# Loading tiles of the expert matrix U by groups of experts over 128 partitions instead of by quadrants of 32 partitions

## The chip, the cores and the metric

The kernel runs on one core of a Trainium2 chip. The metric is the device time of one execution in microseconds (us), the median of several executions. Everything is float32; matrix products run on TensorE as three float32r products of high and low parts.

## What is computed

One layer of a decoder for 512 prompt tokens and 64 sample tokens: normalisation, an input projection, differential attention and a pooling branch, a gated merge, an output projection, and then a channel mixer that picks 16 of 16,384 experts for each token and head. The part that matters here is the mixer:

```python
def peer_block(h, w_q, sub_keys, u, v):
    ...
    experts = jnp.take_along_axis(cidx, top_p, axis=-1)
    gate = jax.nn.softmax(top_s, axis=-1)
    act = jax.nn.gelu(jnp.einsum('nd,nhkd->nhk', h, u[experts]).astype(jnp.float32), approximate=False)
    return jnp.einsum('nhk,nhkd->nd', (gate * act).astype(h.dtype), v[experts])
```

u and v have 16,384 rows of 2,048 numbers, 134 MB each.

## The kernel before

The kernel doesn't gather the chosen rows of u for most tokens. It multiplies all 16,384 rows with 448 of the 576 tokens, 128 experts at a time, takes gelu of every product, stores the result in DRAM, and later multiplies it with a sparse matrix of gates and with v. So the program has a long stage here called the U stage: 128 tiles of U, numbered n, each of 128 experts and 2,048 columns (1 MB). For the other 128 tokens (N_SU) it does gather the chosen rows.

A tile holds four groups e of 32 experts: expert (e, c, n) is row e * 4096 + c * 128 + n of u (`u_tiles`, L355), so within a group, neighbouring experts of a tile lie 1 MB apart in DRAM. The tile has to get onto the chip with partition 32 q + c holding columns 512 q to 512 q + 511 of the experts (e, c), for the four e side by side. VectorE then transposes blocks of 32 by 32 (`turn`, L1745), which puts the contraction dimension on the partitions.

What happens with tile n, and on which engine:

- SP starts two of its four transfers (`load_u`, L650 to L652) once both halves of tile n - 2 are transposed; for the first three tiles (U_SHARED) it starts all four. ScalarE's queue starts the other two (L1189), behind its cast of tile n - 2. The two buffers w_raw take turns.
- VectorE waits for all four transfers (L1743), transposes the tile in two halves into `turned` (L1745).
- ScalarE casts each half to its high part w_hi (L1186), and VectorE subtracts to get the low part w_lo (L1750).
- TensorE runs 48 matmuls of 448 columns (L2403): for each of 16 blocks k, high by high, high by low and low by high. It waits for w_lo of each half.
- ScalarE takes gelu (L1195), and SP stores the result (224 KB, L656).

Between these, VectorE's written order holds the choice of experts (L1760 to L1823) and, from tile 27 on, the 128 dot products of gathered rows (L1832): 8 up to tile 44 and three in two tiles from there to tile 124 (`dots_of`). GpSimd's queue gathers the rows for them (L832, 128 rows of 8 KB in each, a ring of four buffers) and writes the gates into the sparse matrix, 128 numbers of 4 bytes in each of 384 indirect DMAs (`put_gate`, L843).

The V stage follows: it loads v in halves of 512 KB, 128 partitions with 4 KB each (L677), and gathers rows of v on GpSimd's queue.

Of the kernel before, what the change touches and what calls it, by code (L numbers as in the profile page):

```python
# [28 lines left out]
KD = D // P  # L29
# [89 lines left out]
NQ, QR = 4, 32  # L119
# [8 lines left out]
def quadrant(q):  # L128
    return slice(q * QR, (q + 1) * QR)
# [6 lines left out]
def hybrid_step(nc, x_prompt, x_sample, cache_k, cache_v, state_pool, page_table, norm1_g, w_in, b_gate,  # L136
# [4 lines left out]
    with ctx:  # L141
# [28 lines left out]
        w_raw = [r(f"w_raw{s}", [P, KD, P]) for s in range(2)]  # L170
# [184 lines left out]
        u_tiles = peer_u.rearrange("l (e c j) d -> (l c) e j d", c=QR, j=PK)  # L355
# [204 lines left out]
            w, c = tokens(tb), slice(i * D // 2, (i + 1) * D // 2)  # L560
            return x_in[tb][0:w, c], x_stat[0:w, 2 * TB + tb:2 * TB + tb + 1], g_row[0:w, c]

        def u_part(n, s, q):

            dst = w_raw[s][quadrant(q), :, :].rearrange("p k c -> p (k c)").rearrange("p (e d) -> p e d", e=NQ)
            return dst, u_tiles[:, :, n, q * KD * QR:(q + 1) * KD * QR]

        @block.sync
        def _(sp):
# [80 lines left out]
            def load_u(n, s):  # L650
                for q in range(NQ if n < U_SHARED else NQ // 2):
                    sp.dma_start(*u_part(n, s, q)).then_inc(raw_in[s], 16)  # L652
# [272 lines left out]
        def _(act):  # L925
# [255 lines left out]
            def u_high(n, s, first=False):  # L1181
                for i in range(2):
                    act.wait_ge(u_turn, n * 2 + (i + 1))
                    if i == 0 and not first:
                        act.wait_ge(a_done, n - 1)
                    a.copy(w_hi[s][:, 8 * i:8 * i + 8, :], turned[i][:, :, :]).then_inc(u_hi, 1)  # L1186
                    if i == 1 and U_SHARED <= n + 2 < N_U:
                        for quarter in range(NQ // 2, NQ):
                            act.dma_start(*u_part(n + 2, n % 2, quarter)).then_inc(raw_in[n % 2], 16)  # L1189
# [1323 lines left out]
```

## Time and profile before

| | |
|---|---|
| times of three executions | 4154.99, 4157.52 (median), 4165.13 us |
| span of the profiled execution | 4161.2 us |
| PE busy | 4073.5 us, 98% |
| VectorE busy | 2833.5 us, 68% |
| ScalarE busy | 1103.1 us, 27% |
| GpSimd busy | 1398.9 us, 34% |
| bytes moved by DMA | 969.76 MB, mean 233 GB/s |
| mean granted TensorE clock | 0.995 |

The span is measured from the first to the last instruction. The list of times does not say which of them the profiled execution is; only 4165.13 us can hold a span of 4161.2 us, so what lies around the span is some 4 us or the profile is of a further execution. "Busy" PE counts matmuls that overlap one another. DMA share is the mean busy share of the 16 DMA engines of the core; it adds up the times of packets, also where several are under way on one engine at once, and so can pass 1.

### The profile page before, as it was taken

To read this page: it belongs to the slowest core of one execution; us is meant where nothing else is said; L and a number is where in the kernel's file an instruction comes from. 1 tells how busy PE (TensorE), PEld (TensorE's weight loads), DVE (VectorE), ACT (ScalarE), POOL (GpSimd) and SP (SyncE) were. 2 spreads that over 40 slices of the span, in tenths; PEclk is the share of its full clock that TensorE was granted. 3 is DMA by queue.
4 is the path that set the end of the run, shared out by engine and by line. 5 is a ranking of instruction groups with operands and counts; after the bars stand their busy time and mean duration, and the time that the engine had idled before them with its cause. 6 is when DMAs were issued, how large, how long until landed. Compare 5 with 4: busy or idle time off the path is not lost.

```text
span 4161.2 us, 61649 instructions
## 1 busy us (share of the span) xinstructions
PE 4073.5 (98%) x25385; PEld 3642.5 (88%) x25385; DVE 2833.5 (68%) x3874; ACT 1103.1 (27%) x1382; POOL 1398.9 (34%) x1166
## 2 busy tenths in 40 slices
PE   8999999999999999999999999999989999999999
PEld 8999888888899999899999999998867777777777
DVE  4342465442434357798898888888678888888888
ACT  3111352222212122222322222222222222222223
POOL 1112000222000011036577778777034333334320
PEclk9999999999999999999999999999999999999999
DMA  7433228996466545356779999999889999999996
GB/s 207 125 98 109 82 66 210 266 285 209 153 208 201 168 97 117 76 126 134 188 188 282 292 290 299 287 297 284 257 309 350 360 354 353 353 362 346 362 338 235
DMA packets 588393, 969.76 MB, mean 233 GB/s; under 512 B 103617, under 2 KB 399041, under 8 KB 553672
## 3 DMA queue, kind: packets, MB, share of 16 engines
q1 hardware_dynamic: 345344, 415.28, 33.8%
q0 software_dynamic: 134192, 405.57, 30.3%
q10 hardware_dynamic: 108576, 144.97, 12.0%
q8 instruction: 201, 3.29, 0.3%
q14 instruction: 80, 0.66, 0.0%
HBM read 875.20 MB, written 85.95 MB: 231 GB/s over the span
## 4 chain that ended last, share of the span: by engine, by line
PE 83%; DMA 7%; DVE 5%; issue 2%; POOL 1%; ACT 1%; SPq 1%; ACTq 0%; DVEq 0%
PE pair L2055 27%; PE pair L2403 25%; PE pair L2459 24%; DMA k_page<-in_cache_k_dram 4%; PE quad L2055 2%; DMA u_rows<-in_peer_u_dram,e_slot 2%; PE quad L2447 1%; POOL gmat_dram L843 1%; DMA w_raw<-in_peer_u_dram 1%; DVE h_rows L1933 1%; SPq L593 1%; PE quad L2034 1%; DVE v_lo L1913 1%; PE quad L2376 0%; DVE kT_page L1573 0%
## 5 line engine op out<-in xcount | busy, mean ns | idle before, releaser
L2403 PE MATMUL pair<-act_hi,w_hi 128*128 128x448 f32 x2048 | 750.2, 366 | 8.6 <-DVE w_lo L1750 8.6
L2403 PE MATMUL pair<-act_hi,w_lo 128*128 128x448 f32 x2048 | 749.5, 366 | 0.0
L2403 PE MATMUL pair<-act_lo,w_hi 128*128 128x448 f32 x2048 | 749.4, 366 | 0.0
L843 POOL DMA_INDIRECT gmat_dram<-g_val,g_idx x384 | 646.5, 1684 | 267.7 <-DVE g_val L1825 118.6
L2055 PE MATMUL pair<-act_hi,w_hi 128*128 128x288 f32 x3264 | 717.3, 301 | 13.6 <-ACT tmp L1059 5.7
L2055 PE MATMUL pair<-act_hi,w_lo 128*128 128x288 f32 x3264 | 700.8, 296 | 0.0
L2055 PE MATMUL pair<-act_lo,w_hi 128*128 128x288 f32 x3264 | 699.9, 296 | 0.0
L1359 DVE TENSOR_TENSOR w_lo<-w_raw,w_hi 128x2048 fp32r<-128x2048 f32 x102 | 233.2, 2286 | 558.1 <-ACT w_hi L949 558.1
L2459 PE MATMUL pair<-v_hi,wx_hi 128*128 128x512 f32 x1512 | 597.2, 395 | 16.3 <-issue 7.3
L2459 PE MATMUL pair<-v_hi,wx_lo 128*128 128x512 f32 x1512 | 590.5, 391 | 0.0
L2459 PE MATMUL pair<-v_lo,wx_hi 128*128 128x512 f32 x1512 | 589.9, 390 | 0.0
L2055 PEld LDWEIGHTS pair<-act_hi,w_hi 128*128 128x128 f32 x3264 | 524.8, 189 | 52.2 <-issue 46.2
L2055 PEld LDWEIGHTS pair<-act_lo,w_hi 128*128 128x128 f32 x3264 | 527.2, 189 | 0.0
L2055 PEld LDWEIGHTS pair<-act_hi,w_lo 128*128 128x128 f32 x3264 | 527.0, 189 | 0.0
L949 ACT CAST w_hi<-w_raw 128x2048 fp32r<-128x2048 f32 x112 | 213.6, 1907 | 803.2 <-PE pair L2055 706.4
L2403 PEld LDWEIGHTS pair<-act_hi,w_hi 128*128 128x128 f32 x2048 | 384.6, 188 | 42.8 <-issue 7.2
L1248 ACT CAST v_hi<-v_raw 128x1024 fp32r<-128x1024 f32 x252 | 252.5, 1049 | 620.6 <-PE pair L2459 585.8
L2403 PEld LDWEIGHTS pair<-act_lo,w_hi 128*128 128x128 f32 x2048 | 384.7, 188 | 32.5
L2403 PEld LDWEIGHTS pair<-act_hi,w_lo 128*128 128x128 f32 x2048 | 384.6, 188 | 32.5
L1939 DVE TENSOR_TENSOR h_rows<-pair,h_rows 128x512 f32<-128x512 f32 x396 | 272.1, 688 | 166.5 <-PE pair L2459 166.3
L2459 PEld LDWEIGHTS pair<-v_hi,wx_hi 128*128 128x128 f32 x1512 | 284.6, 188 | 115.0 <-issue 40.4
L879 POOL DMA_INDIRECT s_rows<-in_peer_v_dram,e_slot x128 | 125.1, 977 | 713.7 <-DVE h_rows L1933 631.0
(320 smaller groups left out, 5294.8 us busy)
## 6 DMA issues: line engine op xcount, KB each, us to landing
v_raw<-in_peer_v_dram SPq DMA_DIRECT2D x256, 512.0 KB, 7.5
w_raw<-in_peer_u_dram SPq DMA_DIRECT2D x262, 256.0 KB, 6.0
w_raw<-in_peer_u_dram ACTq DMA_DIRECT2D x250, 256.0 KB, 7.4
w_raw<-in_w_in_dram SPq DMA_DIRECT2D x44, 1024.0 KB, 6.4
k_page<-in_cache_k_dram SPq DMA_DIRECT2D x256, 128.0 KB
gelu_dram<-tmp SPq DMA_DIRECT2D x128, 224.0 KB, 10.3
gmat_dram<-zeros SPq DMA_DIRECT2D x48, 512.0 KB, 7.4
a_back<-gelu_dram ACTq DMA_DIRECT2D x128, 192.0 KB, 7.5
```

The source lines that it names most:

```text
L593: sp.dma_start(k_page[n % K_RING][quadrant(q), :].rearrange("p (e x) -> p e x", e=NQ), src).then_inc(page_in[n % K_RING], 16)
L843: pool.indirect_dma_start(out=gmat_cells, out_offset=bass.IndirectOffsetOnAxis(ap=g_idx[:, b, n:n + 1], axis=0), in_=g_val[:, b, n:n + 1], ...
L879: pool.indirect_dma_start(out=s_rows[i % S_RING][:, :], out_offset=None, in_=v_rows, in_offset=bass.IndirectOffsetOnAxis(ap=e_slot[:, i:i ...
L949: a.copy(w_hi[g % 2][:, :, :], w_raw[g % 2][:, :, :]).then_inc(hi_done, 1)
L1248: a.copy(value_parts(n)[0][:, c], v_raw[i % V_RAWS][:, :]).then_inc(v_hid, 1)
L1359: v.tensor_sub(w_lo[g % 2][:, :, :], w_raw[g % 2][:, :, :], w_hi[g % 2][:, :, :].bitcast(F)).then_inc(lo_done, 1)
L1913: v.tensor_sub(lo[:, c], v_raw[i % V_RAWS][:, :], hi[:, c].bitcast(F)).then_inc(v_lod, 1)
L1933: v.scalar_tensor_tensor(h_rows[:, BLOCKS, :], s_rows[i % S_RING][:, :], s_act[:, i:i + 1], h_rows[:, BLOCKS, :], ALU.mult, ALU.add).then_ ...
L1939: v.tensor_add(piece(d), bank(d), piece(d)).then_inc(acc_done, 1)
L2055: op = m_(pair[out][:, hf, 0:TH], w[:, k, :], x[:, k, hf * TH:(hf + 1) * TH], start=(starts and k == ks[0] and i == 0), stop=(ends and k = ...
L2403: op = m_(pair[0][:, n % 2, 0:TU], w[n % 2][:, k, :], x[:, k, 0:TU], start=(k == 0 and i == 0), stop=(k == KD - 1 and i == 2))
L2459: op = m_(bank(d), x[:, tb], w[:, c], start=(start and t == terms[0]), stop=(stop and t == terms[-1]))
```

## The change

Each transfer of a tile now takes one group e, for all four column ranges q: the destination is the e-th run of 512 numbers on all 128 partitions, and the source is 32 rows of U, walked with q outermost, then c. The number of transfers, their queues, their order, their bytes (256 KB each), the pieces of 2 KB (128 in each transfer), the semaphores and every other instruction stay as they are. The tile in w_raw is the same.

```diff
-        def u_part(n, s, q):
-
-            dst = w_raw[s][quadrant(q), :, :].rearrange("p k c -> p (k c)").rearrange("p (e d) -> p e d", e=NQ)
-            return dst, u_tiles[:, :, n, q * KD * QR:(q + 1) * KD * QR]
+        def u_part(n, s, e):
+
+            dst = w_raw[s][:, :, :].rearrange("p k c -> p (k c)").rearrange("p (e d) -> p e d", e=NQ)[:, e, :]
+            return dst, u_tiles[:, e, n, :].rearrange("c (q x) -> q c x", q=NQ)
```

In counts, outermost first: the source was 32 by 4 by 512 and the destination 32 partitions by 4 by 512; now the source is 4 by 32 by 512 and the destination 128 partitions by 512.

## Rows read from the trace of the kernel before

**Rows 1.** Stretches: length, busy time of PE, PEld, DVE, ACT, POOL, clock, DMA share, GB/s
```profile
1739.00:2174.00 435.00, 432.37 (x2205) 396.45 (x2206) 400.56 (x672) 122.09 (x150) 227.85 (x132) 1.00 0.65 155
2174.00:2965.00 791.00, 788.12 (x3875) 727.45 (x3874) 655.75 (x574) 199.28 (x244) 582.86 (x381) 1.00 1.06 287
3100.00:4000.00 900.00, 892.09 (x4090) 690.91 (x4089) 765.43 (x815) 249.41 (x300) 323.53 (x306) 1.00 0.94 355
```

**Rows 2.** Chain that ended last, U stage: start us, us, what
```profile
1909.61 690.70 PE pair L2403 x3408
...
2817.20 188.72 PE pair L2403 x912
3006.88 6.31 DMA v_raw<-in_peer_v_dram
```

**Rows 3.** Timeline of PE: the first instruction after each wait of the U stage
```profile
1739.00 0.44 PE L2403 MATMUL pair<-act_hi,w_hi 128*128 128x448 f32 x1 [3.13 <-DVE w_lo L1750]
1758.87 0.47 PE L2403 MATMUL pair<-act_hi,w_hi 128*128 128x448 f32 x1 [2.63 <-DVE w_lo L1750]
...
2817.20 0.44 PE L2403 MATMUL pair<-act_hi,w_hi 128*128 128x448 f32 x1 [2.88 <-DVE w_lo L1750]
```

**Rows 4.** Waits, 1755 to 3010: who waited for whom, us in total, times, longest
```profile
DVE turned L1745 <- DMA w_raw<-in_peer_u_dram: 59.8, 29, 4.4
DVE u_rows L1832 <- DMA u_rows<-in_peer_u_dram,e_slot: 33.5, 15, 8.7
POOL gmat_dram L843 <- DMA gmat_dram<-g_val,g_idx: 32.1, 6, 7.1
```

**Rows 5.** DMA, 2174 to 2965: queues (packets, MB, share of 16 engines), issues (median landing)
```profile
q0 software_dynamic: 54996, 122.84, 55.1%
q1 hardware_dynamic: 35084, 61.24, 30.4%
q10 hardware_dynamic: 23328, 42.48, 20.0%
...
w_raw<-in_peer_u_dram SPq DMA_DIRECT2D x164, 256.0 KB, 7.2
w_raw<-in_peer_u_dram ACTq DMA_DIRECT2D x162, 256.0 KB, 9.5
gelu_dram<-tmp SPq DMA_DIRECT2D x81, 224.0 KB, 13.0
```

**Rows 6.** DMA of the V stage, 3100 to 4000: queues, and the loads of SP
```profile
q0 software_dynamic: 34015, 173.97, 51.5%
q1 hardware_dynamic: 29035, 105.70, 30.1%
q10 hardware_dynamic: 21747, 39.54, 12.4%
...
v_raw<-in_peer_v_dram SPq DMA_DIRECT2D x203, 512.0 KB, 7.6
```

**Rows 7.** The first eight transfers of U, alone on the DMA engines: timeline, stretch
```profile
1708.77 3.69 SPq L652 DMA_DIRECT2D w_raw<-in_peer_u_dram  x8
...
1709.50:1716.00 6.50, 6.50 (x51) 6.50 (x50) 6.13 (x40) 0.00 (x0) 0.00 (x0) 1.00 0.88 200
```

**Rows 8.** Stretches before and after the first put_gate (L843)
```profile
1740.00:1820.00 80.00, 77.37 (x462) 69.09 (x461) 78.73 (x186) 23.02 (x28) 0.00 (x0) 1.00 0.42 116
1824.00:1980.00 156.00, 156.00 (x765) 142.99 (x764) 141.31 (x221) 42.16 (x54) 103.17 (x57) 1.00 0.63 131
```

**Rows 9.** Instructions by line: duration ns min/median/max, first and last start us
```profile
L652 SPq DMA_DIRECT2D w_raw<-in_peer_u_dram x262: 311/432/1544, 1708.8 to 2963.1; - x131
L1189 ACTq DMA_DIRECT2D w_raw<-in_peer_u_dram x250: 317/373/1474, 1742.6 to 2966.7; - x125
L1745 DVE STREAM_TRANSPOSE turned<-w_raw x256: 1201/1245/1249, 1733.8 to 2982.5; 128x1024 f32<-128x1024 f32 x128
...
L2403 PE MATMUL pair<-act_hi,w_hi x2048: 362/365/472, 1739.0 to 3005.1; 128*128 128x448 f32 x187
```

**Rows 10.** Groups by line, 1758 to 3007: busy us, mean ns | idle before
```profile
L1750 DVE TENSOR_TENSOR w_lo<-turned,w_hi 128x1024 fp32r<-128x1024 f32 x253 | 306.9, 1213 | 77.8 <-ACT w_hi L1186 76.1
L1186 ACT CAST w_hi<-turned 128x1024 fp32r<-128x1024 f32 x251 | 251.1, 1046 | 28.1 <-DVE turned L1745 26.9 <-issue 1.0
L1195 ACT ACTIVATE tmp<-pair 128x448 f32<-128x448 f32 x127 | 69.3, 546 | 881.7 <-PE pair L2403 865.5 <-DMA gelu_dram<-tmp 16.2
```

**Rows 11.** DMA issues of the whole run: KB each, median us to landing
```profile
pool_dram<-tmp POOLq DMA_DIRECT2D x8, 288.0 KB, 2.5
...
out_dram<-in_state_pool_dram POOLq DMA_DIRECT2D x1, 224.0 KB, 6.3
```

**Rows 12.** DMA queues of the whole run: packets, MB, share of 16 engines
```profile
q10 hardware_dynamic: 108576, 144.97, 12.0%
```

## The prediction

> **What bounds the kernel now.** I looked first at the stretches of the U stage [rows 1]: PE is busy for 432.37 of 435 us and 788.12 of 791 us, at a granted clock of 1.00, so TensorE sets the pace there, although the DMA engines have a share of 1.06 in the longer one. The chain of waits says the same: it runs 690.70 us through 3,408 matmuls without leaving PE [rows 2]. At 48 matmuls a tile these are 71 tiles, 9.73 us each. From 1739.0, the first matmul, to about 3006.9, where the chain passes to loads of v, the stage takes 1,268 us. PE's timeline then shows what a faster transfer could give back: three waits of 3.13, 2.63 and 2.88 us [rows 3]. The first two lie at the start, behind VectorE's own work; only the last hangs on DMAs. VectorE does wait for tiles of U, 59.8 us in 29 waits, none over 4.4 us [rows 4], but PE has matmuls in hand meanwhile.
>
> So the loads are hidden, and a better load is worth some 3 us, under the 0.3% (12 us) that a measurement of this kernel can tell from no change. A worse load is hidden only up to 9.73 us a tile. Beyond that the double buffer of w_raw passes every further microsecond on to VectorE's transposes, w_lo and PE, 128 times.
>
> **What the change does to a load.** Instruction counts, bytes, pieces and order stay. Two things differ. The destination now spans 128 partitions. And the shape that is dealt out to the DMA engines differs: outermost counts were 32 and 32, and are now 4 for the source and 128 for the destination.
>
> How a load is dealt out now can be counted. ScalarE's queue holds only loads of U in the second stretch: 162 loads, 23,328 packets [rows 5], which is 144 a load: the 128 pieces and 16 more, one for each engine. The loads of v, with 128 outermost on both sides, come to 29,035 packets for 203, 143 each [rows 6]. Neither 32 nor 128 tells what 4 against 128 does. I take it that shares are cut along the outermost count that both sides have: 16 fits into 32 and 128, but into 4 only 4 does. Then each load goes to four engines, 32 pieces each, and if the choice always starts from the same engine, to the same four from both queues.
>
> The Trainium skill, in "DMA: Bandwidth & Descriptors", section "Why a DMA increments its semaphore by 16 and not by 1", says that the number of engines is the largest one up to 16 that divides the slowest dimension of both patterns, and that transfers from SP and ScalarE take the lowest-numbered ones. By that rule it is four, always the same. No run here shows such a transfer yet. The nearest row is weak: a copy of 8 long rows, 224 KB, landed after 6.3 us where 288 KB of 128 rows took 2.5 us [rows 11].
>
> **What that costs.** One of the four engines has to move, from the first load (1708.8 us) on:
>
> - U: 1 MB a tile, a quarter each, 262,144 B. The price of an engine's time, in rows where queues share engines near their limit: in the V stage queue q1 moved 105.70 MB with 30.1% of 16 engines over 900 us [rows 6], that is 4,334 us and 24.4 GB/s. Per tile 10.74 us, more than PE's 9.73 already; 128 tiles make 1,375 us.
> - Its sixteenth of the stores of gelu: 14,336 B a tile, 0.59 us at the same price, 75 us.
> - Its sixteenth of 128 gathers of 1 MB: 65,536 B. Queue q0, which does such gathers in the V stage, moved 173.97 MB with 51.5%, 23.5 GB/s [rows 6]; 2.79 us each, 357 us.
> - Its sixteenth of 384 puts of gates. Without puts the share is 0.42 at 116 GB/s, with 57 of them 0.63 at 131 [rows 8]; scaled by bytes 0.47 was due, and the excess of 0.16 over 156 us is 24 us, 0.43 us a put. That is at most 164 us for 384, and nothing if they run in the gaps of other packets. I take 80.
>
> Together 1,887 us. That these add up, rather than overlap, I take from the V stage, where three queues make 94% of the engines' time and PE is still fed [rows 6]. The buffers keep the engines busy: when a tile lands, the next is under way, and what lies between a landing and the new load (two transposes of 1.25 us [rows 9], other work of VectorE) is shorter than 10.7 us. Behind the last load some 3 us pass to landing, and 13 us for a transpose, a cast (1.05), a subtraction (1.21) [rows 10] and 48 matmuls. The stage ends at 1708.8 + 1,887 + 16 = 3,612 instead of 3,007: **605 us more**, 4,766 us of span for the profiled 4161.2. The median lies 3.7 us under that span, so 4,762 us.
>
> The price for U is the unknown. From below: nothing is lost, if sixteen engines still share. From above: now a load of U costs more than one of v; on ScalarE's queue 42.48 MB took 20.0% of 791 us by 16 engines [rows 5], 16.8 GB/s, on SP's, with the stores, 15.9, and the first eight loads, with the engines to themselves, reach only 200 GB/s at a share of 0.88 [rows 7]. At 16.2 GB/s the tile costs 16.2 us, and with the full puts the sum is 2,667 us: 1,385 more, 5,543. I take the price of v, since these loads too fill 128 partitions with pieces 1 MB apart, and four engines ask far less than 200 GB/s of the memory together. Downwards, puts free and a third of the gathers hidden give 1,688 us, 406 more, 4,563.
>
> The rest is covered. An issue takes 0.43 us on SP and 0.37 on ScalarE [rows 9]; even at the longest seen, 1.5 us, two a tile hide in SP's waits and in ScalarE's 881.7 us of idle time ahead of gelu [rows 10]. That cover only grows. Gathers and stores land later, but VectorE waits for rows 1.5 times a tile and a ring of four holds 2.7 tiles, over 40 us at the new pace.
>
> **Rivals.**
>
> 1. *Sixteen engines still share a load.* For it: every load in the trace does. Against it: the source has to be cut below its outermost level. The loads would land sooner, as those of v do, 512 KB in 7.6 us [rows 6] against 256 KB in 7.2 and 9.5 [rows 5]. The 2.88 us wait goes and PE stays the bound: 4,152 to 4,158 us, no change. It decides as soon as a tile lands in under 9.73 us. The Trainium skill's "SBUF — State Buffer", section "Door 1: The DMA port swizzle", speaks for this side: 32 partitions reach half of the ports, 128 all of them. The 200 GB/s of the first eight loads agree; it would not show in the time, for PE hides it.
> 2. *Four engines, but not the same for each load.* Four loads of a tile would then cover the sixteen again: 4,157 us, not slower. The packets say nothing on which engines are taken.
> 3. *Four engines, and the dear price, or a lower clock.* U at 16 GB/s as above, 5,543. Or PE, waiting 4 to 6 us a tile, loses its clock: at half of it a tile takes 19.5 us, 2,491 us for 128, which is 5,380. Against it: the waits of 3 us left the clock at 1.00 [rows 1, 3], and a PE at half clock has no more waits.
>
> **Chances.** Four fixed engines at the price of v: 0.77. With the dear price or the clock: 0.09. Sixteen engines: 0.09. Changing fours: 0.05. The first has its own range, 4,563 to 5,150 (half way to the upper bound). The two slower cases hold 0.86, so the range must hold nearly all of them: from 4,560 to 5,350, three quarters of the way to the upper bound, leaving out half of the dear case, the two cases without change and a little of the first. Faster by over 0.3%: 0.01; within: 0.13; slower: 0.86.
>
> **What would show it.** Right: ScalarE's queue with 132 packets a load (some 105,600 in all instead of 108,576 [rows 12]), a mean DMA share in the U stage near 0.46 (U 344, gathers 357, stores 75, puts 80, together 856 us of sixteen engines in 1,873) and some 160 GB/s where 155 and 287 stood; landings of w_raw of 10 to 25 us; VectorE waiting 400 us or more for w_raw, and PE some 600 us for w_lo in L2403; the V stage as before. Wrong: 144 packets a load, landings under 7 us, PE without waits. If the packets are 132 and the landings short, it is rival 2; if waits are long and the sum is not, the price was wrong.

## The result

The changed kernel takes 4786.44 us (median of 4 runs, 4781.87 to 4791.75) against 4159.23 us (4154.99 to 4165.13) of the kernel before in the same comparison: a ratio of 1.1493, with a 95% interval from 1.1468 to 1.1518, **627 us slower**. The prediction was 4,762 us, with a range from 4,560 to 5,350.

### The profile page after: what moved, and what is told of

Read it like the earlier page. It is cut to its first block, busy times and chain, and to the rows that moved or that the text cites. A ratio compares the mean times of both kernels' runs of the same rounds, so it can differ in the third digit from the quotient of the medians.

```text
span 4780.1 us, 61649 instructions
## 1 busy us (share of the span) xinstructions
PE 4229.5 (88%) x25385; PEld 3737.4 (78%) x25385; DVE 2827.9 (59%) x3874; ACT 1110.8 (23%) x1382; POOL 1397.0 (29%) x1166
## 4 chain that ended last, share of the span: by engine, by line
PE 52%; DMA 35%; DVE 9%; issue 1%; SPq 1%; ACT 1%; ACTq 0%; DVEq 0%
DMA w_raw<-in_peer_u_dram 31%; PE pair L2055 25%; PE pair L2459 21%; DVE turned L1745 3%; PE quad L2055 2%; DMA k_page<-in_cache_k_dram 2%; DVE w_lo L1750 2%; PE quad L2447 1%; DMA gelu_dram<-tmp 1%; SPq L652 1%; DVE h_rows L1933 1%; PE quad L2034 1%; DVE v_lo L1913 0%; PE quad L2214 0%; PE quad L2258 0%
## 5 line engine op out<-in xcount | busy, mean ns | idle before, releaser
L2403 PE MATMUL pair<-act_hi,w_hi 128*128 128x448 f32 x2048 | 815.5, 398 | 465.2 <-DVE w_lo L1750 464.6
L2403 PEld LDWEIGHTS pair<-act_hi,w_hi 128*128 128x128 f32 x2048 | 419.0, 205 | 547.8 <-DVE w_lo L1750 458.3
L2403 PE MATMUL pair<-act_lo,w_hi 128*128 128x448 f32 x2048 | 796.6, 389 | 0.0
L2403 PE MATMUL pair<-act_hi,w_lo 128*128 128x448 f32 x2048 | 793.8, 388 | 0.0
L1745 DVE STREAM_TRANSPOSE turned<-w_raw 128x1024 f32<-128x1024 f32 x256 | 318.7, 1245 | 794.6 <-DMA w_raw<-in_peer_u_dram 789.8
L843 POOL DMA_INDIRECT gmat_dram<-g_val,g_idx x384 | 632.1, 1646 | 280.6 <-DVE g_val L1825 121.4
L2055 PEld LDWEIGHTS pair<-act_hi,w_hi 128*128 128x128 f32 x3264 | 526.2, 190 | 50.0 <-issue 43.9
L2055 PEld LDWEIGHTS pair<-act_lo,w_hi 128*128 128x128 f32 x3264 | 528.4, 190 | 0.0
L2055 PEld LDWEIGHTS pair<-act_hi,w_lo 128*128 128x128 f32 x3264 | 528.1, 190 | 0.0
L2403 PEld LDWEIGHTS pair<-act_lo,w_hi 128*128 128x128 f32 x2048 | 419.4, 205 | 37.6
L2403 PEld LDWEIGHTS pair<-act_hi,w_lo 128*128 128x128 f32 x2048 | 416.7, 203 | 40.4
L832 POOL DMA_INDIRECT u_rows<-in_peer_u_dram,e_slot x128 | 185.7, 1451 | 748.6 <-DVE s_act L1832 685.1
L1195 ACT ACTIVATE tmp<-pair 128x448 f32<-128x448 f32 x128 | 69.8, 545 | 1354.3 <-DMA gelu_dram<-tmp 1287.9
## 6 DMA issues: line engine op xcount, KB each, us to landing
gelu_dram<-tmp SPq DMA_DIRECT2D x128, 224.0 KB, 25.7
```

What stands on the lines that cost most here:

```text
L832: pool.indirect_dma_start(out=u_rows[i % U_RING][:, :], out_offset=None, in_=u_rows_dram, in_offset=bass.IndirectOffsetOnAxis(ap=e_slot[:, ...
L843: pool.indirect_dma_start(out=gmat_cells, out_offset=bass.IndirectOffsetOnAxis(ap=g_idx[:, b, n:n + 1], axis=0), in_=g_val[:, b, n:n + 1], ...
L1195: a.activation(tmp[:, n % 2, 0:TU], pair[0][:, n % 2, 0:TU], ACT.Gelu).then_inc(a_gelu, 1)
L1745: v.transpose(turned[i][:, :, :].rearrange("p k (e c) -> p e k c", c=QR), raw[:, :, 8 * i:8 * i + 8, :]).then_inc(u_turn, 1)
L2055: op = m_(pair[out][:, hf, 0:TH], w[:, k, :], x[:, k, hf * TH:(hf + 1) * TH], start=(starts and k == ks[0] and i == 0), stop=(ends and k = ...
L2403: op = m_(pair[0][:, n % 2, 0:TU], w[n % 2][:, k, :], x[:, k, 0:TU], start=(k == 0 and i == 0), stop=(k == KD - 1 and i == 2))
```

## The profile after

The first stretch below is the U stage from its first matmul to its last; the second, from 2174 to 2965, is one of [rows 1]; the third lies in the V stage (columns as in [rows 1]).

```profile
1743.30:3617.70 1874.40, 1412.20 (x6274) 1250.59 (x6275) 1066.56 (x1267) 338.74 (x407) 817.89 (x512) 0.87 0.55 162
2174.00:2965.00 791.00, 564.17 (x2441) 497.98 (x2439) 415.44 (x415) 127.93 (x153) 386.33 (x242) 0.86 0.59 170
...
3700.00:4600.00 900.00, 889.73 (x4080) 687.66 (x4079) 763.83 (x813) 251.17 (x302) 325.41 (x308) 1.00 0.94 356
```

The U stage grew from 1,267 to 1,874 us. In the second stretch PE got through 2,441 matmuls instead of 3,875, at a granted clock of 0.86 instead of 1.00. And the DMA engines, on average, did less: share 0.59 instead of 1.06, 170 GB/s instead of 287. So TensorE waits for data while the sixteen DMA engines together move 0.59 of the bytes that they moved before in the same time. The V stage is what it was.

The waits from 1700 to 3700 (who waited for whom, us in total, times, longest) answer to [rows 4]:

```profile
ACT tmp L1195 <- DMA gelu_dram<-tmp: 1287.9, 109, 18.9
DVE turned L1745 <- DMA w_raw<-in_peer_u_dram: 789.8, 116, 15.0
...
PE pair L2403 <- DVE w_lo L1750: 464.6, 108, 11.2
```

VectorE waits 789.8 us for tiles of U, instead of 59.8; PE waits 464.6 for VectorE. The largest row, ScalarE behind the stores of gelu, is not what sets the pace; run 7 below shows it.

The queues of the whole run (packets, MB, share of 16 engines) show how a load is dealt out:

```profile
q1 hardware_dynamic: 342200, 415.26, 27.2%
q10 hardware_dynamic: 105576, 144.95, 9.1%
```

ScalarE's queue lost 3,000 packets against [rows 12], which is 12 for each of its 250 loads; SP's lost 3,144, 12 for each of 262. A load has 132 packets: its 128 pieces, and 4 more where there were 16.

Of the issues (KB each, median us to landing), the loads of U have no landing in this profile; others do:

```profile
gelu_dram<-tmp SPq DMA_DIRECT2D x128, 224.0 KB, 25.7
...
u_rows<-in_peer_u_dram,e_slot POOLq DMA_INDIRECT x128, 11.1
```

These are medians of the whole run: a store of gelu lands after 25.7 us, where it took 10.3 before, and a gather after 11.1, where it took 17.1. The landing of a load can be read from the timeline only as the time from its issue to the transpose that waits for it. SP issues the loads of one tile at 2533.13, and VectorE, which has waited 11.33 us for them, starts on that tile at 2562.59: 29.5 us, the time of three tiles at the old pace.

## The experiments

Each time is the median of its comparison; the kernel before ran beside each and had medians of 4161.35 us (runs 1, 2, 3 and 5), 4171.41 (4, 6, 7 and 8) and 4169.45 (9 and 10). Ratios are to the kernel before of the same comparison, with a 95% interval. The edits are cut to the lines that matter; `...` marks a cut. Tiles per stretch are matmuls in a stretch divided by 48.

**1. The rows outermost, the destination unchanged.**

```diff
-            return dst, u_tiles[:, e, n, :].rearrange("c (q x) -> q c x", q=NQ)
+            return dst, u_tiles[:, e, n, :].rearrange("c (q x) -> c q x", q=NQ)
```

> Same destination of 128 partitions, same 128 pieces of 2 KB, same queues; the source is walked with the 32 rows outermost and the four column ranges inside, so the outermost counts are 32 and 128 (partition 4c+q then holds what partition 32q+c should, so the products mean nothing). Theory (shares are cut along the outermost count that both sides have): sixteen engines again, 144 packets a load, 108,576 on ScalarE's queue, TensorE is the bound and the time is that of the kernel before, 4,150 to 4,165 us. Rival (loads of 128 partitions, or the pattern that doesn't match in shape, are dear in themselves): 4,700 to 4,800 us as with the change, with VectorE waiting some 800 us for w_raw.

4155.1 us, ratio 0.9978 (0.9964 to 0.9992). ScalarE's queue over the whole run, as in [rows 12]:

```profile
q10 hardware_dynamic: 108576, 144.97, 10.7%
```

And its U stage, in a stretch of [rows 1]:

```profile
2174.00:2965.00 791.00, 791.00 (x3905) 732.98 (x3904) 662.50 (x576) 199.59 (x246) 584.45 (x385) 1.00 0.93 289
```

144 packets a load again, and PE without a wait. One pair of letters in the source's order makes 631 us. So 128 partitions as such are not dear, and neither are unlike shapes on the two sides. On the contrary, these are the better loads: VectorE waits 1.8 us for w_raw in all where it waited 59.8, and the gathers land after 8.0 us where they took 17.5. How much of that the 128 partitions do is not separated here: the source is also walked in whole rows of 8 KB, where the kernel before takes 2 KB from each row in turn. The 0.2% is the most that the change could have brought, and even that is not shown to come from the loads, since run 3, with loads of the old kind, has the same ratio (0.9982).

**2 and 3. Two outermost, and its control.** Eight loads a tile instead of four, each for one group and half of the partitions; and eight loads by quadrants:

```diff
+            e, half = divmod(i, 2)
+            ps = slice(64 * half, 64 * half + 64)
+            dst = w_raw[s][ps, :, :].rearrange("p k c -> p (k c)").rearrange("p (e d) -> p e d", e=NQ)[:, e, :]
+            return dst, u_tiles[:, e, n, :].rearrange("c (q x) -> q c x", q=NQ)[2 * half:2 * half + 2]
...
```

```diff
+            q, part = divmod(i, 2)
+            es = slice(2 * part, 2 * part + 2)
+            dst = w_raw[s][quadrant(q), :, :].rearrange("p k c -> p (k c)").rearrange("p (e d) -> p e d", e=NQ)[:, es, :]
+            return dst, u_tiles[:, es, n, q * KD * QR:(q + 1) * KD * QR]
...
```

> Eight loads a tile of 128 KB, each of one group of experts and half of the partitions: outermost counts 2 and 64. Theory: two engines carry all of U, 21.5 us a tile at 24.4 GB/s an engine, 22.9 at 22.9; 128 tiles make 2,750 to 2,930 us, with the sixteenths of stores, gathers and puts 3,260 to 3,440, and the kernel 6,130 to 6,320 us; 66 packets a load. Rival (it is always four engines, or the round trip of the loads and not the engines sets the pace): 4,750 to 5,000 us.

> Control for the run with two outermost: eight loads a tile of 128 KB too, but by quadrants of 32 partitions as in the kernel before, each of two groups of experts (outermost 32 and 32). Theory: sixteen engines, 80 packets a load (64 pieces and 16), the issues hide, 4,150 to 4,170 us. Rival (the number of loads costs time): four more issues of some 0.4 us a tile on two queues, 4,200 to 4,400 us.

Two outermost: 6055.83 us, ratio 1.4526 (1.4470 to 1.4583), a little under the expected 6,130 to 6,320 and far from the rival. The control: 4158.12 us, ratio 0.9982 (0.9966 to 0.9998); more loads cost nothing here. ScalarE's queue with two outermost:

```profile
q10 hardware_dynamic: 105576, 144.95, 7.1%
```

and in the control:

```profile
q10 hardware_dynamic: 112576, 144.98, 11.7%
```

Without the loads of U the queue has 72,576 packets (108,576 less 250 times 144). So each of the 500 loads has 66 packets in the first, 64 pieces and 2, and 80 in the control, 64 and 16.

**4. Eight outermost.**

```diff
+        u_pairs = peer_u.rearrange("l (e c j t) d -> (l c) e j (t d)", c=QR, j=PK // 2, t=2)
...
-            return dst, u_tiles[:, e, n, :].rearrange("c (q x) -> q c x", q=NQ)
+            two = u_pairs[16 * (n % 2):16 * (n % 2) + 16, e, n // 2, :]
+            return dst, two.rearrange("c (q x) -> q c x", q=2 * NQ)
```

> The source is walked with eight column ranges of two neighbouring rows outermost and 16 such pairs of rows inside; destination, pieces, bytes as with the change (which rows stand in a tile is another, so the products mean nothing). Outermost counts 8 and 128. Theory: eight engines, 136 packets a load (106,576 on ScalarE's queue); U costs them 131,072 B a tile, 5.2 to 5.4 us; hidden up to tile 44, from there with stores, gathers and puts 10.7 to 10.9 us against 9.73: some 80 to 100 us more than before, 4,190 to 4,270 us. Rival (what doesn't divide by sixteen falls to four, or outermost counts don't matter and a source that jumps is dear): 4,700 us or more.

4317.62 us, ratio 1.0370 (1.0337 to 1.0402), 48 us over the expected range. The queue:

```profile
q10 hardware_dynamic: 106576, 144.96, 10.7%
```

That is 136 a load, 128 pieces and 8, as expected. From 2400 to 2800:

```profile
2400.00:2800.00 400.00, 349.59 (x1589) 315.52 (x1587) 266.64 (x230) 83.82 (x100) 258.53 (x166) 0.93 0.88 241
```

That is 12.1 us a tile, 1.2 more than the sum of shares. One wait stands beside this that the sum holds for nothing: in these 400 us VectorE waits 64.9 us, in 17 waits, for gathered rows, and 67.0 us for w_raw. The changed kernel has no wait for rows in its whole stage. How much of the 1.2 us this wait makes is not shown.

**5. Without the gathers.** In `gather_u`'s loop and `dot`:

```diff
-                    if i + U_RING < N_SU:
-                        pool.wait_ge(dot_done, DOT + i + 1)
-                        gather_u(i + U_RING)
+                    pass
...
-                dve.wait_ge(u_row_in[i % U_RING], 16 * (i // U_RING + 1))
+                dve.wait_ge(u_row_in[i % U_RING], 16)
...
```

> The changed kernel without 124 of the 128 gathers of rows of U (the dot products run on what is there, scaled by nothing, so their results are left out). Theory (four engines are full, and the time of their shares adds up): 124 x 2.79 us less, 346 us, some 4,440 us, the bound still the loads. Rival (the pace is set by the round trip of the stores of gelu, for which ScalarE waits 1,288 us, or of the loads): less than 100 us of difference, 4,690 us or more.

4389.98 us, ratio 1.0530 (1.0491 to 1.0570): 396 us less than the changed kernel, 3.2 us for each gather left out instead of 2.79. With the puts done too, only loads of U and stores are left:

```profile
2850.00:3100.00 250.00, 230.64 (x1098) 206.94 (x1097) 180.42 (x159) 56.02 (x67) 0.00 (x0) 0.99 0.31 117
```

1,098 matmuls are 22.9 tiles, 10.93 us each, where the sum has 10.74 + 0.59 = 11.33. Each of the four engines moves 276,480 B in 10.93 us (a quarter of a tile and a sixteenth of a store), 25.3 GB/s. The trace's records of single packets show the four as well: in these 250 us, the 2 KB pieces of both queues together are under way four at a time in 69% of the time, and more than five at a time in under 1%.

**6. Fewer products.** A third of the matmuls of the stage left out of the changed kernel:

```diff
-                    for i, (w, x) in enumerate(((w_hi, act_hi), (w_hi, act_lo), (w_lo, act_hi))):
+                    for i, (w, x) in ((0, (w_hi, act_hi)), (2, (w_lo, act_hi))):
```

> The changed kernel with the product of high weights by low activations left out in the U stage (32 matmuls a tile instead of 48, 6.5 us instead of 9.73 at full clock). Theory (the four engines set the pace of nearly the whole stage): 4,765 to 4,790 us, a few us less at the end of the stage and in its first tiles. Rival (TensorE, with the granted clock down to 0.83, is part of the pace): 2 to 3 us a tile less, 4,400 to 4,600 us.

4783.6 us, ratio 1.1477 (1.1449 to 1.1504): not to be told from the change. So neither TensorE nor its lower clock is in the pace.

**7. Three buffers for gelu.** The stores' landing is 25.7 us after the change (median), 10.3 before:

```diff
+        g_use = [n % 3 if n < 120 else n % 2 for n in range(N_U)]
+
+        def g_buf(n):
+            return g_third[:, :] if g_use[n] == 2 else tmp[:, g_use[n], 0:TU]
...
```

> The changed kernel with three buffers instead of two for gelu's result up to tile 120, so that ScalarE waits for the store of three tiles ago. Theory (ScalarE's 1,288 us of waits for stores fill time in which the loads are under way): 4,770 to 4,790 us, the same. Rival (a store's landing, 27.8 us of the 32 us of two tiles, is in the loop that sets the pace): clearly faster, 4,700 us or less.

4789.69 us, ratio 1.1491 (1.1465 to 1.1518): the same. The wait only changes its name:

```profile
ACT w_hi L1193 <- DVE turned L1753: 901.3, 216, 13.2
DVE turned L1753 <- DMA w_raw<-in_peer_u_dram: 794.0, 108, 15.1
ACT tmp L1203 <- DMA gelu_dram<-tmp: 36.8, 4, 11.4
```

ScalarE's wait for stores falls from 1287.9 to 36.8 us, it waits for the transposes instead, and VectorE's wait for U stays at 794. The longest row of a list of waits was that of an engine with time to spare.

**8. Every other tile by quadrants.**

```diff
+            if n % 2:
+                return dst[quadrant(e)], u_tiles[:, :, n, e * KD * QR:(e + 1) * KD * QR]
+            return dst[:, e, :], u_tiles[:, e, n, :].rearrange("c (q x) -> q c x", q=NQ)
```

> Even tiles are loaded as in the changed kernel, odd tiles by quadrants as in the kernel before. Theory (the shares of the four fullest engines add up, and count only where they pass TensorE's 9.73 us): U costs them 131,072 + 32,768 B a tile, 7.0 us at 23.5 GB/s; with stores 0.6, 7.6 us up to tile 44, hidden; from there with 1.5 gathers and the puts 12 to 12.5 us a tile, 80 tiles: 180 to 220 us more than before, 4,340 to 4,380 us. Rival (what counts is each load's own time, so half of the tiles cost what they cost with the change): half of the 627 us, 4,470 us.

4564.86 us, ratio 1.0943 (1.0914 to 1.0972): worse than both expectations; half of the loads cost more than half of the loss. VectorE's transposes and SP's issues:

```profile
2599.43 1.25 DVE L1747 STREAM_TRANSPOSE turned<-w_raw 128x1024 f32<-128x1024 f32 x1 [11.05 <-DMA w_raw<-in_peer_u_dram]
...
2627.22 1.25 DVE L1747 STREAM_TRANSPOSE turned<-w_raw 128x1024 f32<-128x1024 f32 x1 [11.53 <-DMA w_raw<-in_peer_u_dram]
```
```profile
2603.09 1.15 SPq L654 DMA_DIRECT2D w_raw<-in_peer_u_dram  x2
```

An even tile lands at 2599.4, the next load for its buffer is issued at 2603.1 and lands at 2627.2. In the 3.7 us between no narrow load is under way, since the other buffer holds a wide one. The shares of two tiles make some 24.5 us (U 13.4, stores 1.2, three gathers 8.4, puts 1.5); with 3.7 that is near the 27.8 us between the landings. The sum had taken for granted that the next load is always waiting. That the gap is the cause is so far an argument; run 9 tests it.

**9. Half of every tile by quadrants.** Two loads as with the change, four of 128 KB by quadrants:

```diff
+            if i < 2:
+                return dst[:, i, :], u_tiles[:, i, n, :].rearrange("c (q x) -> q c x", q=NQ)
+            q = i - 2
+            return dst[quadrant(q), 2:4, :], u_tiles[:, 2:4, n, q * KD * QR:(q + 1) * KD * QR]
...
```

> Of every tile, two groups of experts are loaded as with the change (two loads on SP, outermost 4) and the other two by quadrants (four loads of 128 KB on ScalarE's queue, outermost 32): the same bytes for the four engines over two tiles as in the run that alternates tiles (4,565 us), but loads for them are under way in both buffers at once. Theory (alternating tiles left the four engines idle between the landing of an even tile and the issue of the next, 4 to 5 us in 28): that time goes, 12 to 12.9 us a tile from tile 44 on, 4,340 to 4,430 us. Rival (the four engines' price is dearer when both kinds mix): 4,530 to 4,600 us.

4486.1 us, ratio 1.0757 (1.0731 to 1.0784): between the two expectations. It is 79 us less than in run 8, where a gap of 3.7 us in two tiles makes some 150 us over the 80 tiles from tile 44 on; so the gap explains at most part of what run 8 lost. From 2400 to 2800 a tile takes 13.4 us (1,431 matmuls), some 1.2 over the shares, as in run 4. At 3.2 us a gather, as run 5 has it, 0.6 of these are explained. The other half stays open.

**10. The kernel before, with the quadrants sorted differently to the two queues.**

```diff
-        def u_part(n, s, q):
+        def u_part(n, s, i):
+
+            q = (0, 2, 1, 3)[i]
```

> The kernel before, with SP loading quadrants 0 and 2 of each tile and ScalarE's queue 1 and 3, instead of 0, 1 and 2, 3: all else is the same. Theory (loads of U are hidden behind TensorE): 4,150 to 4,165 us, the same within 0.3%, however the landings move. Side question: if quadrants 0 and 1 share what 2 and 3 don't use, SP's and ScalarE's loads get in each other's way less while each queue sends its own two, and landings of 7.2 and 9.5 us in the late stretch fall by 1 us or more; if not, they stay within half a microsecond.

4159.44 us (median of twelve, two of them 4199.83 and 4213.99), ratio 1.0001 (0.9972 to 1.0029): the same, as the theory has it. The side question: landings are 6.9 and 9.0 us instead of 7.2 and 9.5 in the stretch of [rows 5], so by the stated measure the answer is no. Other things moved more, in one profile of each kernel: gathers land after 11.6 us instead of 17.5, VectorE's wait for w_raw falls from 59.8 to 37.1 us, and the first eight loads run at 229 GB/s instead of the 200 of [rows 7].

## Why the prediction came out as it did

**The bound before, and what was to be gained.** Right: run 1 has better loads on all sixteen engines, VectorE hardly waits for them, and the time stays that of the kernel before, within 0.3%.

**How a load is dealt out.** Right, and shown by count: 16, 8, 4 and 2 outermost give 16, 8, 4 and 2 extra packets a load in runs 1, 4, the change and run 2, with the same 128 or 64 pieces of 2 KB. That it is always the same four, for both queues, shows in the number of 2 KB pieces of U that are under way at once from 2174 to 2965: over five in 52% of the time before, in 0.3% after, though both queues have loads under way. With two outermost (2500 to 4500) it is two pieces in 71% of the time and never more than four. The times follow the count too: 4155, 4318, 4786 and 6056 us. The Trainium skill states this rule ("DMA: Bandwidth & Descriptors", section "Why a DMA increments its semaphore by 16 and not by 1"); these runs agree with its number of engines at each step. Rival 1 and rival 2 are out.

**The sum.** The stage takes 607 us more where 605 were predicted. The rest of the profile's 619 lies before its first matmul (4 us) and behind the stage (7); why is not shown. The forecast is 24 us short in all: 14 in the span, 4780.1 instead of 4,766, and 10 in taking the median 3.7 us under the span, where it lies 6.3 over. The parts were less exact than the whole: loads and stores take 10.93 us a tile or less, not 11.33, and a gather 3.2, not 2.79 (run 5). Over the stage these errors, some 50 us each, cancel. Part of this is luck: in runs 4, 8 and 9 the same sum fell short by 1.2 us a tile and more, and in run 2 it was at least 74 us too long. The assumption that fails in run 8, that the next load always waits behind the one under way, holds in the changed kernel, where both buffers are loaded through the same four engines; for runs 4 and 9 the shortfall is explained in part only. What the puts cost was not measured by itself.

**What was wrong.** Of rival 3, the clock did fall, to 0.87 on average over the stage, though the prediction argued from three waits that it would not. It cost nothing, because PE still waits (run 6). PE's waits came to 465 us, not 600, because PE is busy for 1,412 us, where 128 tiles of 9.73 us make 1,245. The mean DMA share was 0.55, not 0.46, at the 162 GB/s that were forecast as 160: the packets of the stage took longer than they were priced, the gathers' 430 us of sixteen engines instead of 357, those of the puts 126 instead of 80, those of U 367 instead of 344. The loads land later than the 10 to 25 us that were named as a sign: after 29.5 us in the case above. And gathers do not land later, as the prediction said, but sooner, 11.1 us instead of 17.1; that twelve of the engines have little else to do is a likely reason, not a shown one. Besides the loads, only the stores land later. That VectorE does not wait for rows was right, but there were no later landings for the ring of buffers to cover.

**The better loads.** On ScalarE's queue of run 1, 42.76 MB take 15.0% of 16 engines in the stretch where 42.48 took 20.0% [rows 5], 22.5 GB/s an engine instead of 16.8. It buys nothing as long as TensorE sets the pace. The Trainium skill ("SBUF — State Buffer", section "Door 1: The DMA port swizzle") has 32 partitions on half of the ports and 128 on all; these numbers agree with it, and those of run 10 in part, but in run 1 the walk through whole rows of U is a second possible cause that no run takes apart.

## What to carry to other kernels

Look at a transfer's outermost count on both sides before anything else: a source rearranged so that a count of 4 stands outermost puts the whole transfer on four of sixteen engines, even where the other side has 128. It shows as packets missing from the queue's count, and as a low mean DMA share beside an engine that waits for DMAs. A load that hides behind TensorE has little to give and much to lose; price it as bytes of the fullest engine against the time of a tile, with everything else that engine carries, and check that a next load is always queued. Such a sum came within a few us of the changed stage, with two errors that cancelled, where the four engines are far over TensorE's pace; where they are only somewhat over it (runs 4 and 9), it was 1.2 us a tile too low.

## What the runs showed of the hardware that was not expected

TensorE's clock fell again and again in the changed U stage, to the lower of its two levels (1.2 instead of 2.4 GHz) in 57 stretches that make 474 us together, although PE is busy for 1,412 of 1,874 us; single waits of 3 us had left it at 1.00 [rows 1, 3]. In run 6, with a third fewer matmuls, the mean from 2800 to 3200 is 0.75.

An issue can block its queue. A store of gelu takes SP 0.345 us to issue before the change (median) and 4.6 us after it, with single ones such as this:

```profile
2613.51 11.72 SPq L656 DMA_DIRECT2D gelu_dram<-tmp  x1
```

And the loads whose two sides differ in shape take longer to issue: the median of SP's loads of U went from 432 to 562 ns with the change, of ScalarE's from 373 to 537; in run 1, where the loads do not wait, they are 600 and 580. Loads of v, with 128 partitions and the same shape on both sides, take 328 ns in the kernel before, so it is not the 128 partitions. The time is hidden here.
